# Sample and meta tokens as one 48-token stream, with block 0's mixer interleaved twelve ticks behind it

**Trace summary.** One profiled execution on the slowest core, in us unless ns is written; L12 is line 12 of the kernel. 1 busy time (PEld: TensorE's weight loads), 2 busy tenths in 40 slices (PEclk: granted clock), 3 DMA queues, 4 the chain that ended last, 5 costly groups with the idle time before them and its releaser, 6 DMA issues.

```text
span 3158.7 us, 39239 instructions
## 1 busy us (share of the span) xinstructions
PE 2558.1 (81%) x11988; PEld 1176.9 (37%) x11988; DVE 2189.3 (69%) x5635; ACT 689.3 (22%) x2526; POOL 2020.1 (64%) x2131
## 2 busy tenths in 40 slices
PE   7787889777888789777888888777987788877666
PEld 2554444233523354233523353234523353333111
DVE  2364887588756877588757887588757877688453
ACT  2121222112311122112311222112221222111112
POOL 0131667766777667766777667766776667766775
PEclk9789999988988889988988899888988899877667
DMA  7363999999999999999999999999999999999998
GB/s 268 132 204 133 384 396 400 419 419 398 391 407 419 412 382 404 419 419 395 399 418 419 418 398 400 419 418 387 401 419 419 411 394 419 418 418 380 417 420 363
DMA packets 339982, 1212.73 MB, mean 384 GB/s; under 512 B 41064, under 2 KB 41200, under 8 KB 339776
## 3 DMA queue, kind: packets, MB, share of 16 engines
q0 software_dynamic: 304128, 1107.43, 87.7%
q1 hardware_dynamic: 35648, 102.80, 8.4%
HBM read 1205.21 MB, written 4.87 MB: 383 GB/s over the span
## 4 chain that ended last, share of the span: by engine, by line
PE 37%; DMA 28%; DVE 14%; issue 10%; POOL 7%; ACT 3%; POOLq 0%; SPq 0%; DVEq 0%; ACTq 0%
PE bank L487 22%; DMA ring<-peer_v,idxv 21%; PE acc L487 14%; DMA ring<-peer_u,idx 7%; POOL ring L463 7%; DVE ring L1510 5%; ACT xn L904 1%; DVE xc L1368 1%; ACT coefv L904 1%; DVE topi L1287 1%; DVE kw L1285 1%; DVE tops L1286 0%; DVE tops L1284 0%; DVE topi L1288 0%; ACT wv L904 0%
## 5 line engine op out<-in xcount | busy, mean ns | idle before, releaser
L487 PE MATMUL acc<-ring,wv 128*32 128x512 f32 x4224 | 1276.2, 708 | 488.4 <-DMA ring<-peer_v,idxv 370.0
L1510 DVE SCALAR_TENSOR_TENSOR ring<-ring,xcur 128x1024 f32<-128x1024 f32 x1056 | 1282.7, 1219 | 543.8 <-DMA ring<-peer_u,idx 527.6
L463 POOL DMA_INDIRECT ring<-peer_u,idx x1056 | 1015.6, 962 | 626.0 <-issue 403.1
L463 POOL DMA_INDIRECT ring<-peer_v,idxv x1024 | 970.4, 948 | 444.0 <-issue 264.3
L487 PEld LDWEIGHTS acc<-ring,wv 128*32 128x32 f32 x4224 | 170.1, 115 | 1135.9 <-DMA ring<-peer_v,idxv 840.6
L487 PEld LDWEIGHTS bank<-xT,win 128*128 128x128 f32 (+1 forms) x2304 | 277.1, 191 | 100.4 <-issue 95.5
L487 PE MATMUL bank<-xT,win 128*128 128x128 f32 (+1 forms) x2304 | 308.0, 291 | 3.9 <-ACT xT L904 2.4
L904 ACT ACTIVATE wv<-rep,coefv 128x32 f32<-128x32 f32 x1024 | 258.8, 312 | 53.2 <-PE acc L487 51.6
L487 PEld LDWEIGHTS bank<-xT,qk 128*128 128x128 f32 x1024 | 159.5, 246 | 86.3 <-issue 86.3
L487 PE MATMUL bank<-win,xT 128*128 128x512 f32 (+3 forms) x368 | 187.8, 645 | 1.9 <-ACT xT L904 1.9
L487 PE MATMUL bank<-xT,qk 128*128 128x128 f32 x1024 | 172.3, 337 | 0.1
(11 more groups left out here) (231 smaller groups left out, 2251.2 us busy)
## 6 DMA issues: line engine op xcount, KB each, us to landing
qk<-wq SPq DMA_DIRECT2D x64, 512.0 KB, 6.5
t<-wq SPq DMA_DIRECT2D x64, 512.0 KB, 6.8
ring<-peer_u,idx POOLq DMA_INDIRECT x1056, 7.6
ring<-peer_v,idxv POOLq DMA_INDIRECT x1024, 7.7
win<-w_in SPq DMA_DIRECT2D x6, 2048.0 KB, 15.1
ring<-wq SPq DMA_DIRECT2D x16, 512.0 KB, 5.0
wout<-w_out SPq DMA_DIRECT2D x1, 4096.0 KB, 21.5
xn<-x_prompt SPq DMA_DIRECT2D x8, 512.0 KB
```

Source lines behind the costliest of these rows:

```text
L463: pool.indirect_dma_start(out=ring[:, slot, :], out_offset=None, in_=(peer_u, peer_v)[which], in_offset=bass.IndirectOffsetOnAxis(ap=rows_ ...
L487: return nc.tensor.matmul(out, lhsT, rhs, start=start, stop=stop)
L1510: stt(row, row, 1.0, xcur[:, :], ALU.mult, ALU.mult, accum_out=dots[:, column(b, e):column(b, e) + 1]).then_inc(s_dot, 1)
```

**Old kernel.**

| what | value |
| --- | --- |
| time, median of 3 runs (lowest to highest) | 3154.93 us (3139.44 to 3157.83) |
| span of the profiled execution | 3158.7 us, beside runs of 3157.83, 3154.93 and 3139.44 us |
| TensorE / VectorE / ScalarE / GpSimd busy | 2558.1 (81%) / 2189.3 (69%) / 689.3 (22%) / 2020.1 (64%) |
| gathers of U rows, of V rows | 1056, 1024 + 32 |
| HBM read, mean rate | 1205.21 MB, 383 GB/s |
| mean granted TensorE clock | 0.856 |

**Task.**

```python
def mixer(xn, conv_hist, h0, c0, n0, m0, w_in, ...):
    proj = xn @ w_in
    xl, gl, q, k, v, o, gates = jnp.split(proj, cuts, axis=-1)
    xc, conv_new = causal_conv(xl, conv_hist, conv_w, conv_b)
    h_lru, h_last = rglru(xc, ..., h0, reset_first)
    y_lru = h_lru * gelu(gl)
    (c1, n1, m1), hm = mlstm_run((c0, n0, m0), q, k, v, ig, lf, lead)
    ...
    return jnp.concatenate([y_lru, y_m], -1) @ w_out, (conv_new, h_last, c1, n1, m1)

def peer(xn, wq, keys1, keys2, u_tab, v_tab):            # for each block of 128 tokens
    qh = (xb @ wq).reshape(PEER_BLOCK, PEER_HEADS, 2, PEER_HALF)
    ...                                                  # top 16 of 128 keys twice, top 16 of their 256 sums
    act = gelu(einsum('td,thkd->thk', xb, u_tab[e])) * gate
    return einsum('thk,thkd->td', act, v_tab[e])

meta = meta_tokens                                       # 16 tokens ahead of the prompt, dropped from y_prompt
hp = concatenate([meta, x_prompt]);  hp = hp + mixer(rmsnorm(hp), zeros, lead=16);  hp = hp + peer(rmsnorm(hp))
hs = x_sample (32 tokens);           hs = hs + mixer(rmsnorm(hs), given states);    hs = hs + peer(rmsnorm(hs))
y = rmsnorm(...), and the states after each of the two streams
```

**Change tried.**

- Sample and meta tokens are one stream of 48 tokens in one pass, `first(tick)`. The convolution and the scan of the RG-LRU run over 51 columns (32 tokens, 3 zeros, 16 tokens). The meta tokens' part of the memory matrix is four matmuls of their own, copied to `C`. The separate meta pass is gone, with the wait for the sample's state stores and the resets ahead of it.
- `first` has small buffers of its own, laid into ring slots 4 to 9 and into `final_bc`, and uses the four PSUM banks of `acc` and `xcur`. `final_bc` is loaded later.
- Block 0's mixer runs in the same loop as `first`, twelve ticks behind, on the general tiles and banks.
- The sample's queries (32 ticks) come behind both. Block 0's queries (`ahead`) begin 22 ticks into them and go on beside the sample's gathers, which have no mixer beside them any more. The query weights of the sample take 4 ring slots instead of 5.
- The gates' columns and the second group of `W_in` are loaded ahead of the small LRU matrices, the keys and the rest later; `x_prompt` of block 0 is loaded early.

```diff
-QUERY_SLOTS = 5
+QUERY_SLOTS = 4
-MIXER_PACE = 5
-MIXER_LEAD = 3
+FIRST_LAG = 12
+SAMPLE_TICKS = 32
+SAMPLE_LEAD = 22
+T_TAKE_UP = 26
+SUM_LEAD = 3
...
+        h_f = place(6, 0, D_MODEL)
+        sigo_f = place(7, 0, 512, HEADS)
...
+        xn_f = final_bc
...
+        fbank = [acc[:, 0:512], acc[:, 512:1024], xcur[:, 0:512], xcur[:, 512:1024]]
+        fA, fB, fC, fD = fbank
...
+            def first(tick):
+                n, m = SAMPLE, BOTH
...
+                if tick == T_XL:
+                    pe.wait_ge(s_win[0], 16)
+                    pe.wait_ge(s_xt, 1)
+                    project_rows(fA[0:m, :], 0, 512)
...
+                    for f in range(FT):
+                        mm(by4(fA)[:, f, 0:SCAN], wa[:, f, :], xc_f[:, f, :])
...
+                if tick == T_CHUNK + 2:
+                    pe.wait_ge(s_kw, 1)
...
+                    for f in range(HEADS):
+                        last = mm(pair(fbank[f // 2])[:, f % 2, :], kw_f[n:m, f, :], vt_f[n:m, f, :])
+                    last.then_inc(f_cm_ps, 1)
...
-            for tick in range(T_MIXER, BLOCK_TICKS):
-                mixer(0, 0, SAMPLE, True, tick)
-            for tick in range(T_MIXER, BLOCK_TICKS):
-                mixer(1, 1, META, False, tick)
-                query_sample(tick)
-            take_up(None)
-            for step in range(LAG + MIXER_LEAD):
-                if MIXER_LEAD <= step < SAMPLE - LAG + MIXER_LEAD:
-                    expert_sum(None, step - MIXER_LEAD)
-                for t in range(T_MIXER + MIXER_PACE * step, T_MIXER + MIXER_PACE * (step + 1)):
-                    mixer(2, 1, P, True, t)
-                    for head in range(PEER_HEADS):
-                        if t < BLOCK_TICKS:
-                            query(0, head, t - query_start(head))
-                        if t < BLOCK_TICKS and t - BLOCK_TICKS == spread_tick(head):
-                            spread_choice(0, head)
+            def ahead(t):
+
+                for head in range(PEER_HEADS):
+                    query(0, head, t - query_start(head))
+                    if t - BLOCK_TICKS == spread_tick(head):
+                        spread_choice(0, head)
+
+            for tick in range(T_MIXER, T_QUERY0 + FIRST_LAG):
+                first(tick)
+                mixer(0, tick - FIRST_LAG)
+            for tick in range(SAMPLE_TICKS):
+                query_sample(T_SAMPLE_Q + tick)
+                if tick == T_TAKE_UP:
+                    take_up()
+                ahead(T_QUERY0 + tick - SAMPLE_LEAD)
+            for step in range(LAG + SUM_LEAD):
+                t = T_QUERY0 + SAMPLE_TICKS - SAMPLE_LEAD + step
+                if t < BLOCK_TICKS:
+                    ahead(t)
+                if SUM_LEAD <= step < SAMPLE - LAG + SUM_LEAD:
+                    expert_sum(None, step - SUM_LEAD)
```

More of the change, by code:

```diff
@@ L161, in program, with place @@
         choice = kflat
[L163 to L171, removed]
+        small_f = sb("small_f", [P, 44])
+        hst_f = small_f[:, 0:4]
+        den_f = small_f[:, 4:8]
+        hstat_f = small_f[:, 8:12]
+        stat_f = small_f[:, 12:18]
+        mst_f = small_f[0:HEADS, 18:19]
+        dg4_f = small_f[0:HEADS, 20:24]
+        cols_f = small_f[:, 24:44].rearrange("p (a h) -> p a h", a=5)
+        def place(slot, lo, width, f=None):
+            flat = ring[:, slot, lo:lo + width]
+            return flat if f is None else flat.rearrange("p (f t) -> p f t", f=f)
+        rowbuf_x, rowbuf_y = place(4, 0, 512), place(4, 512, 512)
+        kw_f = place(4, 0, 512, HEADS)
+        vt_f = place(5, 0, HEADS * (HEAD + 1), HEADS)
+        c_pairs = [place(5, 516, 2 * (HEAD + 1), 2), place(8, 728, 2 * (HEAD + 1), 2)]
+        xc_f = place(5, 774, FT * SCAN, FT)
+        h_f = place(6, 0, D_MODEL)
+        sigo_f = place(7, 0, 512, HEADS)
+        qT_f = sigo_f
+        kT_f = place(7, 512, FT * BOTH, FT)
+        rows_f = [place(7, 704 + BOTH * r, BOTH)[0:HEADS, :] for r in range(6)]
+        gates_f = place(7, 992, 2 * HEADS)
+        xT_f = place(8, 0, CM * BOTH, CM)
+        xl_f = place(8, 384, FT * (SCAN + CONV_W - 1), FT)
+        G_f = place(8, 600, FT * SAMPLE, FT)
+        t3_f, t4_f = place(9, 0, 512, FT), place(9, 512, 512, FT)
+        xn_f = final_bc
+        t1_f = final_bc[:, 0:512].rearrange("p (f t) -> p f t", f=FT)
+        t2_f = final_bc[:, 512:1024].rearrange("p (f t) -> p f t", f=FT)
+        xT_s = place(7, 0, CM * SAMPLE, CM)
+        qrow_s = place(7, 256, 256)
+        q2_s = place(7, 512, 256, 2)
+        choice_s = place(9, 0, 512)
+        rowbuf = {"xl": rowbuf_x, "gates": gates_f, "gl": rowbuf_y, "q": rowbuf_x, "k": rowbuf_y}
         def wq_s(ft):
@@ L375, in _ @@
             sp.dma_start(bg[:, :], b_gates).then_inc(s_small, 16)
-            sp.dma_start(keysT[:, :, :], keys).then_inc(s_small, 16)
             load_win(0)
[L378 to L381, removed]
+            sp.dma_start(xn[:, :], x_prompt[0:P, :]).then_inc(s_x, 16)
+            sp.dma_start(xl_f[:, :, 0:CONV_W - 1], conv0).then_inc(f_state_in, 16)
+            sp.dma_start(hst_f, lru0).then_inc(f_state_in, 16)
+            for b in range(2):
+                sp.dma_start(c_pairs[b], c0[:, 2 * b:2 * b + 2, :]).then_inc(f_state_in, 16)
+            sp.dma_start(mst_f, m0).then_inc(f_state_in, 16)
+            load_win(6)
+            load_win(1)
             sp.wait_ge(s_zero, 2)
@@ L393, in _ @@
                 sp.dma_start(wq_s(ft), wq[ft]).then_inc(s_wq_s[ft], 16)
-            store_states(0, 0, 0)
+            sp.wait_ge(s_xc, 1)
+            sp.dma_start(conv_out[0], xl_f[:, :, SAMPLE:META_AT]).then_inc(f_state_out, 16)
+            sp.wait_ge(s_lru, 1)
+            sp.dma_start(lru_out[0], hst_f).then_inc(s_state_out, 16)
+            sp.wait_ge(s_c, 1)
+            for b in range(2):
+                sp.dma_start(c_out[0][:, 2 * b:2 * b + 2, :], c_pairs[b]).then_inc(f_state_out, 16)
+            sp.dma_start(m_out[0], mst_f).then_inc(s_state_out, 16)
+            load_wq(0, range(2))
             for ft in range(QUERY_SLOTS, 2 * PEER_HEADS):
@@ L514, in mixer @@
-            def mixer(v, w, n, full, tick, b=None):
-                if tick == T_XT:
[L517 to L529, removed]
+                    last = mm(out, xT_f[:, c, :], win[:, c, lo:lo + width], start=c == 0, stop=c == CM - 1)
@@ new lines, in project_part, with mixer @@
+            def project_part(b, lo, part):
+                return project(by4(b)[:, part, :], lo + P * part, P)
+            def mixer(w, tick, b=None):
+                if tick == T_XT:
+                    if w:
+                        pe.wait_ge(s_c, w + 1)
+                        pe.wait_ge(s_lru, w + 1)
+                        pe.wait_ge(s_q2, w * 16)
+                    pe.wait_ge(s_xn, streams_before(w) + 1)
+                    for c in range(CM):
+                        last = nc.tensor.transpose(by4(bank[2 + c // 4])[:, c % 4, :], xn[:, c * P:(c + 1) * P], ident[:, :])
+                    last.then_inc(s_xt_ps, 1)
@@ L575, in mixer @@
                     if f == 0:
[L576 to L579, removed]
+                        pe.wait_ge(s_gl, streams_before(w) + 1)
+                    last = project_part(bC, 1536, f)
                     if f == FT - 1:
@@ L622, in mixer @@
                     for a, r in enumerate((3, 1, 2)):
-                        mm(bD[tokens_of(v, n), HEADS * a:HEADS * a + HEADS], rows[r][:, 0:n], ident[0:HEADS, 0:HEADS])
+                        mm(bD[:, HEADS * a:HEADS * a + HEADS], rows[r][:, :], ident[0:HEADS, 0:HEADS])
                     mm(bD[:, 16:20], ones4[:, :], dg4[:, :]).then_inc(s_cols_ps, 1)
-                if full and tick - T_O in WIDE_PARTS:
+                if tick - T_O in WIDE_PARTS:
                     part = WIDE_PARTS.index(tick - T_O)
@@ L633, in mixer @@
                         last.then_inc(s_o_ps, 1)
-                if full and tick == T_CHUNK:
-                    pe.wait_ge(s_v, projected(v))
-                    pe.wait_ge(s_m2, v + 1)
+                if tick == T_CHUNK:
+                    pe.wait_ge(s_v, streams_before(w) + 1)
+                    pe.wait_ge(s_m2, streams_before(w) + 1)
                     for f in range(HEADS):
                         sel = spread(ident[0:HEADS, f:f + 1], 1, P)
-                        mm(by4(bA)[:, f, 0:n], sel, rows[5][:, 0:n])
-                        last = mm(by4(bB)[:, f, 0:n], sel, rows[4][:, 0:n])
+                        mm(by4(bA)[:, f, :], sel, rows[5][:, :])
+                        last = mm(by4(bB)[:, f, :], sel, rows[4][:, :])
@@ L842, in beside @@
                 if more:
-                    mixer(b + 3, b + 2, P, True, tick, b)
+                    mixer(b + 1, tick, b)
                     for head in range(PEER_HEADS):
@@ new lines, in rows_out, with rstd_f, first @@
+                act.wait_ge(f_rows_ps, rows_count(name))
+                a(rowbuf[name][0:BOTH, :], b[0:BOTH, 0:width], ACT.Copy).then_inc(f_rowbuf, 1)
```

(148 more changed lines are left out.)

937 lines of the change are left out of this document (593 added, 344 removed).

**After the run.** The edit saved 0.5% of the run time.

| | before | after |
| --- | --- | --- |
| median | 3152.49 us (20 runs, 3139.44 to 3162.65) | 3137.31 us (20 runs, 3129.35 to 3150.18) |
| ratio | | 0.995, 95% interval 0.994 to 0.9961 |
| span of the profiled execution | 3158.7 us | 3129.4 us |

The account below looks back on a forecast made before the run. Gathers (DMA at 407 GB/s) bind from 340 us on, so the change only moves their start: 24 us from block 0's earlier first gather, 8 at full rate, 3 from the meta pass; 3155 - 35 = 3120 us, range 3096 to 3147.

Parts of the forecast that it names:

- The joint stage: 48-token stream and block 0's mixer interleaved: TensorE nearly full, cost about the sum of both, ending near 173 us.
- From there to the first gather: From the joint stage's end to the sample's first gather: 37 us as before, so the gather comes near 210 us.
- without the meta pass 3 us less: Between the sample's queries and its picks: the meta pass no longer sits there, gaining some 3 us more.
- The first ten gathers: Start of the sample's gathers: still stalled by the ring and the second pick, 23 us for the ten.
- The other 36 gathers: Rest of the sample's gathers, no mixer following: about 1.3 us each, 47 us; block 0's first gather near 280 instead of 304.
- The next 22 gathers: The gathers from block 0's first on: 36 us before, 28 needed at full rate, another 8 us gained.
- The sum: Whole kernel: 24 us from block 0's earlier start, 8 us and some 3 us more, 35 us in all.
- The way to the other side: Each engine waits for the slower stream: joint stage ends near 215 us, block 0 starts no earlier, time 3165 us.

**Why the prediction was right in its direction and more than twice too large.**

**The main cause of what was gained.** The gain of 15 us comes from running block 0's mixer beside the 48-token stream. With it put behind that stream instead, and everything else of the change kept, the kernel took 3161.95 us, a ratio of 1.0022 (1.0008 to 1.0036) to the kernel before, against 0.995 with the two interleaved. The joint stage (the 48-token stream and block 0's mixer together) ended at 177.6 us with interleaving and at 193.8 us without, for the same 155.9 us of TensorE work. Without it the 101st gather came at 387.36 us, level with the kernel before the change (387.81), against 371.76 us with it. The rest of the change, with the meta pass dropped and the sample's gathers without a mixer beside them, gains nothing as it stands. The median without interleaving lies 23 to 25 us above that with it, 7 to 9 us more than the start shows; the cause of that rest stays open.

**The main cause of what was missed.** Block 0's first two picks (9 us of VectorE each) stand in VectorE's program order ahead of and between the sample's first dot products. Each dot frees the ring slot of a gather, so the gathers waited and DMA ran at 298 GB/s for 86 us. With the same picks moved behind the sample's 18th dot, one tick after each dot, the kernel took 3116.78 us (ratio 0.9881, 0.9861 to 0.9902), and block 0's first gather was issued at 272.54 us instead of 297.38. That it came so near to the forecast 3120 us is partly luck: moving the picks also took 9.9 us out of the first ten gathers, which the forecast had put at 23 us, and this made up for the joint stage, which ended 4.6 us later than forecast, and for the 22 gathers from block 0's first on, which took 32.2 us where the forecast had 28.

Point by point:

- *The joint stage costs about the sum of the two mixers' TensorE work and ends near 173 us.* The mechanism was right, the end 4.6 us late: it ended at 177.57 us, with TensorE busy 155.9 of the 166 us from 12 us on.
- *From there to the first gather 37 us as before, which puts it near 210 us; without the meta pass 3 us less.* It took 33.3 us, 3.7 less than before, and the 3 us were used up by the later end of the joint stage: the first gather was issued at 210.87 us. That the meta pass is the reason for the 3.7 us was not tested by itself.
- *The first ten gathers take 23 us, as before.* The number held (22.5 us to 233.36 us), but by another cause. Before, the sample's second pick and what was left of the meta pass filled VectorE until the first dot at 159.42 us, 20.9 us after the first gather. After, the meta pass was gone and block 0's first pick stood in its place: the first dot came at 231.32 us, 20.5 us after the first gather. With block 0's picks moved away the first ten took 12.6 us, so this step was right by luck.
- *The other 36 gathers go at 1.3 us each, 47 us, because no mixer runs beside them.* This is the step that failed. They took 64.0 us (233.36 to 297.38 us). The mixer was gone from beside them, but the change had put block 0's second pick there, a cost that the forecast had at nothing; its 9 us and its waits came between dots of 1.22 us each. The ten gathers from the 11th to the 21st took 25.8 us, where they had taken 12.7 before the change and took 12.5 with the picks moved and spread: some 13 of the 17 us are this. The other 26 took 38.3 us where the forecast had 34, with waits behind 268 us when both picks were done; with the picks moved and spread they still took 36.5. So the last 4 us are only in part the picks, and the rest of them was not taken apart.
- *The next 22 gathers, at full rate, gain another 8 us.* Right: 27.5 us instead of 36.7, a gain of 9.2.
- *The sum.* The start of block 0 moved by 6.8 us instead of 24, plus 9.2: 16.1 us by the 71st gather (328.03 against 344.11 us), and 15 us in the medians. Against the forecast 35 us some 19 are missing: 17 in the 36 gathers and 4.6 in the joint stage, less about 2.5 us that the other steps did better.
- *The way to the other side, engines that wait for the slower stream until 215 us.* It did not come: TensorE was busy 155.9 us in the joint stage with the mixers interleaved and 155.9 us with one behind the other, and its idle time fell from 26 to 10 us. The blocking order of an engine's program did bite, but one stage later and on VectorE.

That it is VectorE's time at that place and not another load is shown from the other side too: 11.3 us of multiplications that nobody reads, put ahead of the sample's first eight dots, made the kernel 12 to 13 us slower (ratio 0.9992, 0.9979 to 1.0005) and stretched the time from the sample's first gather to block 0's from 86.5 to 93.9 us. (Block 0's first gather came 10.3 us later in all, but 2.9 of these were there ahead of the added work.) Releasing the ring slots of the small buffers about 5 us sooner changed nothing (ratio 0.9956, 0.9939 to 0.9973; block 0's first gather at 297.39 against 297.38 us); the next gather only waited 12.24 us for the first dot instead of 4.07. With the picks behind the 18th dot but two ticks of them after each, the kernel took 3129.29 us (ratio 0.9928): the gathers ran ahead and then waited again where one dot followed another only after 3.6 to 5.6 us, pick and waits included, while a pair of gathers takes 2.5 us at full rate (one every 1.24 us). Spread to one tick per dot, the dots of the first pick followed each other after 2.6 us on average, and the waits became short: the longest gap of the gathers between 237 us and block 0's first one was 2.33 us (at 248.67 us), against 5.31 us (at 275.40 us) with two ticks. Which weighed more with two ticks per dot, VectorE's own time or its waits for TensorE's scores, was not taken apart.

The Trainium skill, "Perfetto Trace Analysis", section "Optimization Strategy", says that where the limiting engine changes over the kernel, interleaving the stages may help. The trace agrees for the mixers, 16.3 us sooner; for the picks between the dots, the interleaving as first written cost 21 us against the same picks moved and spread.

**What to carry to other kernels.**

When work is taken away from beside a stage, look at what the new program order puts there in its place, engine by engine: read each engine's list from the first instruction that feeds the limiting resource, and count what stands ahead of it. The limit was DMA, yet the thing to order well was VectorE, because its dots free the slots that the gathers need. Work that is not urgent yet (block 0's picks) belongs behind the urgent dots, and spread so thinly that dot and pick together about fit into the time of the transfers beside them (here 2.6 us against 2.5).

**What the runs showed of the hardware that was not expected.**

TensorE pays for the same idle time a second time. In the kernel after it executes nothing from 235.7 to 266.5 us, while the gathers wait; the first window below (20 us, in the columns of the windows above) shows a granted clock of 0.50 of full speed, that is 1.2 GHz, after 0.98, all but the full 2.4 GHz, in the joint stage.

```profile
240.00:260.00 20.00, 0.00 (x0) 0.00 (x0) 19.59 (x46) 0.00 (x0) 9.33 (x10) 0.50 0.65 199
260.00:280.00 20.00, 13.46 (x49) 6.53 (x50) 13.01 (x27) 3.13 (x14) 11.81 (x14) 0.70 0.96 337
280.00:300.00 20.00, 17.16 (x46) 4.54 (x45) 8.60 (x14) 1.94 (x8) 13.66 (x16) 1.00 1.02 413
```

The first expert sum behind that idle time then takes twice as long as the next ones, by TensorE's timeline:

```profile
266.54 3.59 PE L526 MATMUL acc<-ring,wv 128*32 128x512 f32 x4 [30.82 <-ACT wv L1054]
...
273.05 1.90 PE L526 MATMUL acc<-ring,wv 128*32 128x512 f32 x4
```

It costs 1.7 us for that sum, and 1.0 us for the 16 query matmuls behind it (3.06 us at 270.06 us, against 2.05 us for 16 of the same shape at 277.13 us), small beside the 17 us. The Trainium skill, "TensorE: Matmul & The Clock Gate", section "What's actually happening", has the idle array at 1.2 GHz; the rows agree.
